# Filter work and sums of x squared on TensorE ahead of h, x normalised during the modulation, two first blocks interleaved

## The chip, the cores and the metric

One Trainium2 chip, eight cores, one program on all of them. Cores 0 to 3 are one die, cores 4 to 7 the other. Six cores take 171 latent tokens each (cores 0 to 5), two take 128 context tokens each. The time of a run is that of its slowest core, in microseconds (us).

## The reference

One layer of a hybrid backbone and a final norm, all in 32-bit floats. What matters here is its first part:

```
mod = silu(c) @ w_ada + b_ada                    # 6 x 1024 values
h   = rmsnorm(x, n1) * (1 + sc1) + sh1           # sh1, sc1: the first 2 x 1024 of mod
u   = h @ w_in                                   # Hyena, FNet, RG-LRU, gates
h2  = sin(f*(sin(f*(feats @ fw1 + fb1)) @ fw2 + fb2));  k = (h2 @ fw3) * decay
k   = k * rsqrt(sum(k*k) + eps);  kf = rfft(k)   # Hyena filters: need neither x nor c
```

Behind it come long convolutions by FFT, a Fourier mixer, two-way recurrent scans, gated merging and a SwiGLU feed-forward part.

## The kernel before

Every core computes the projections that need all 1,024 tokens for itself, as 16 blocks of 128 channels ("blk") and 4 half-width blocks for the Fourier mixer ("fn"), in the order blk 0 to 7, fn 0 to 3, blk 8 to 15. A block is a 1024x1024 by 1024x128 product. h and the weights are split into a high and a low float32r part, so a block is 48 products of 128x512 (three partial products, `split_product`, for 8 slices k of the input channels and 2 halves of the tokens). The weight tiles, 512 KB each, come through a ring of four buffers (`raw`) on the DMA queue of SP, in the order of `STREAM`; SP waits for the user of tile n-4 before it asks for tile n. ScalarE rounds a tile to its high part ("low" items, `split_high`), VectorE subtracts (`split_low`).

`first_half()` returns one list of items, PH1, and each engine walks through that list and does its own share of every item, so the list sets the order on all engines. In the list stand, beside the blocks:

- `rms`, `rstd`: ScalarE squares the 8 slices of x, VectorE adds them up, TensorE sums over partitions with a matrix of ones, ScalarE takes the root, VectorE inverts (L1181, L1450, L909, L1187, L1377).
- `ada` j: tile j of w_ada (48 of them). VectorE multiplies it by the row of silu(c) and sums along the row (L1464). The first 16 tiles give shift and scale of h and stand ahead of `h`.
- `h`: for each slice VectorE scales x (L1481), ScalarE adds the shift and rounds (L1194), VectorE subtracts (L1476). Block 0 waits for each slice.
- The filters: `f0s`, `f1`, `f1s` are two layers of sines, `w3` splits the last weights, `taps` (unit u of 4, part 0 or 1) are 8 products of 128x512 on TensorE (L901, L902), multiplied by the decay on VectorE (L1357); `sq`, `sr`, `ss` are squares, row sums and column sums of the taps; `kb` inverts the norm; `bf` q (16 of them) is a butterfly on VectorE (L187 to L199), and `K` q is its DFT on TensorE (L944, 8 products of 128x256 in full float32, each of which the trace shows as two records).
- `rmsh`, `hown`: the same norm for the core's own tokens. `sp`: softplus of a parameter.

Before, `f0s` and `f1` stand among the first `ada` tiles, all other filter work stands behind `h`: `taps` of unit 0 beside block 2, `bf` 0 ahead of block 2, `K` 0 behind block 3, then one `K` behind each block, until `K` 15 behind the 19th. From block 3 on two `ada` tiles follow each block. When the list is done, GpSimd waits for the last stores and signals `first_over`; the second half starts with SP asking for `ident` and the stored blocks (L766, L739), behind the weight tiles `x2` and `ry` of the core's own projections (L984).

Of the kernel before, what the change touches and what calls it, by code (L numbers as in the profile page):

```python
# [305 lines left out]
MOD_TILES, MOD_FIRST, MOD_AFTER = 6 * KD, 2 * KD, 3  # L306
# [26 lines left out]

def first_half():

    blocks = BLOCKS
    s = [("rms", 0)]
    between = {1: [("rstd", 0)], 2: [("rstd", 1)], 4: [("f0s", 0), ("f1", 0)]}
    for j in range(MOD_FIRST):
        s += [("ada", j)] + between.get(j, [])  # L340
    s += [("h", 0), ("f1s", 0), ("w3", 0)]
    steps = 4 * len(UNITS)
    modulation = iter(range(MOD_FIRST, MOD_TILES))
    for n, block in enumerate(blocks):

        u, step = divmod(n - 1, 4)
        taps_due = n >= 1 and u < len(UNITS)
        s += [("low", x) for x in early_splits(n + 1)]
        if taps_due and step == 1:
            s += ([] if u else [("taps", u, 0)]) + [("taps", u, 1), ("sq", u, 0)]  # L350
        if n >= 4 and (n - 4) % 4 == 0 and (n - 4) // 4 < len(UNITS):
            s.append(("kb", (n - 4) // 4))
        if 0 <= n - 2 < steps:
            s.append(("bf", n - 2))
        if taps_due and step in (1, 2):
            s.append(("sr", u, step - 1))
        if taps_due and step == 0 and u:
            s.append(("taps", u, 0))

        after = [("K", n - 3)] if 0 <= n - 3 < steps else []  # L360
        tiles = [("ada", j) for _, j in zip(range(2 if n >= MOD_AFTER else 0), modulation)]
        if n == 8:
            s += after + tiles[:1]
            after, tiles = [], tiles[1:]
        if n == 9:
            s.append(("hown", 0))
        s.append(block)
        if n == 0:
            s.append(("rmsh", 0))
        s += [("low", x) for x in late_splits(n + 1)]  # L370
        if taps_due and step == 1:
            s.append(("sq", u, 1))
        if taps_due and step == 2:
            s.append(("ss", u))
        s += after
        if n in (7, 9, 11):
            s.append(("sp", (n - 7) // 2))
        s += tiles
    return s
# [65 lines left out]
def ring_orders():  # L445
    small, wide, a, b = [("f", 0, 0), ("f", 0, 1)], [], [], []
    for kind, i, *rest in PH1:
# [4 lines left out]
        if kind == "rms":  # L452
            small += [("rms", 0), ("rms", 1)]
# [32 lines left out]
def build_program(nc, dr):  # L486

    ctx = ExitStack()
    with ctx:
# [44 lines left out]
        shift0 = sb(st, "shift0", [P, KD])  # L534
        f_w1, f_w2 = sb(st, "f_w1", [FILT_EMB, P]), sb(st, "f_w2", [FILT_HID, P])
        f_vec, f_bias = sb(st, "f_vec", [P, 3]), sb(st, "f_bias", [P, 2])
        w_hi = [sb(st, f"w_hi{s}", [P, D], F32R) for s in range(2)]
        w_lo = [sb(st, f"w_lo{s}", [P, D], F32R) for s in range(2)]
# [3 lines left out]
        xsq = [temps1[:, 4 * s:4 * s + 4, :].rearrange("p a b -> p (a b)") for s in range(2)]  # L542
        xsq_sum = temps1[:, 8:12, :].rearrange("p a b -> p (a b)")
        rstd = ab1[:, 8:12, :].rearrange("p a b -> p (a b)")
# [57 lines left out]
        small_order, wide_order, a_order, b_order = ring_orders()  # L602
        SMALL = Ring(sem, "small", ps[4:8], small_order)
# [5 lines left out]
        filt_in, w3_in, decay_in = sem("filt_in"), sem("w3_in"), sem("decay_in")  # L609
        c_in, vec_in, const_in, halo_in = sem("c_in"), sem("vec_in"), sem("const_in"), sem("halo_in")  # L610
# [19 lines left out]
        xsq_made, xsq_used, xsq_summed = sem("xsq_made"), sem("xsq_used"), sem("xsq_summed")  # L630
# [58 lines left out]
        def _(sp):  # L689
# [15 lines left out]
            for k in range(KD):  # L705
                sp.dma_start(x_in[:, k, :], dr["x"][k]).then_inc(x_loaded[k], 16)
# [411 lines left out]
        def _(act):  # L1118
# [31 lines left out]
            for kind, i, *rest in PH1:  # L1150
# [22 lines left out]
                if kind == "sp" and i < 2:  # L1173
                    softplus_part(i)
# [646 lines left out]
```

## Time and profile before

| | us |
|---|---|
| median of 3 runs | 1026.26 |
| lowest, highest | 1024.46, 1052.26 |
| the profiled execution | 1021.47 |
| span of its slowest core (core 3) | 1019.7 |
| TensorE busy on core 3 | 911.1 (89%) |
| VectorE, ScalarE, GpSimd busy | 625.6, 298.7, 194.4 |

The profile shows one execution on the slowest core. Lines of the page's groups read: line, engine, operation, output<-inputs, shapes, count, then busy time and mean ns. A product in full float32 has two records, one in float32r has one. A TensorE clock of 1.0 is 2.4 GHz, 0.5 is 1.2 GHz.

### The profile page before, as it was taken

What the parts mean: (1) busy time and instruction counts of PE and PEld (TensorE: products, weight loads), DVE (VectorE), ACT (ScalarE), POOL (GpSimd) and SP (SyncE); (2) the same over time, 40 slices, a digit from 0 to 9 for tenths busy, and PEclk for the clock granted to TensorE, in tenths of its full rate; (3) what the DMA queues carried; (4) which work ended last, traced back from release to release, by engine and by line L of the source; (5) the groups of instructions that cost most, each with busy time, mean ns of one, the idle gap of its engine ahead of it and who ended that gap; (6) DMA issues with size and microseconds to landing.
All of it is one profiled execution on the core that took longest, in us unless ns stands there. A gap on an engine that the chain in (4) does not pass through costs nothing.

```text
span 1019.7 us, 11595 instructions; the slowest of 8 cores (994.0 to 1019.7 us)
## 1 busy us (share of the span) xinstructions
PE 911.1 (89%) x4380; PEld 769.9 (76%) x4380; DVE 625.6 (61%) x1052; ACT 298.7 (29%) x378; POOL 194.4 (19%) x209
## 2 busy tenths in 40 slices
PE   2238889999999979998999899999998998999994
PEld 0026567789897768886878778797766998999993
DVE  4888887798779988525659978679743522000002
ACT  5235121330331321214454615243475011000001
POOL 0000010010120010102442363841664000000000
PEclk9569788787889978887889878888898999999998
DMA  8691243345345343358615532238322675777772
GB/s 261 193 322 55 83 141 112 109 164 171 129 137 179 109 178 136 116 176 293 205 53 165 186 124 89 84 106 273 97 80 66 192 217 164 219 223 226 230 229 40
DMA packets 50365, 161.43 MB, mean 158 GB/s; under 512 B 6051, under 2 KB 10740, under 8 KB 49414
## 3 DMA queue, kind: packets, MB, share of 16 engines
q1 hardware_dynamic: 44454, 140.77, 44.5%
q0 software_dynamic: 5856, 19.93, 5.1%
q8 instruction: 35, 0.57, 0.3%
q14 instruction: 20, 0.16, 0.0%
HBM read 140.04 MB, written 20.63 MB: 158 GB/s over the span
## 4 chain that ended last, share of the span: by engine, by line
PE 60%; DVE 23%; DMA 6%; issue 4%; ACT 3%; POOL 2%; SPq 1%; DVEq 0%; ACTq 0%; POOLq 0%
PE ps L984 17%; PE ps L879 6%; PE ps L881 6%; PE ps L880 6%; PE ps L944 5%; PE ps L1108 5%; DMA raw<-in_weights 4%; PE ps L1021 4%; PE ps L1054 2%; DVE t_b L1607 2%; DVE ab L196 1%; DVE raw L1464 1%; PE ps L1044 1%; DVE spec L187 1%; DVE spec L190 1%
## 5 line engine op out<-in xcount | busy, mean ns | idle before, releaser
L879 PE MATMUL ps<-h_hi,w_hi 128*128 128x512 f32 x256 | 111.0, 434 | 23.5 <-DVE h_lo L1476 23.5
L984 PE MATMUL ps<-h,raw 128*128 128x171 f32 x704 | 108.0, 311 | 2.8 <-DVE h L1640 2.8
L881 PE MATMUL ps<-h_hi,w_lo 128*128 128x512 f32 x256 | 108.1, 422 | 0.0
L880 PE MATMUL ps<-h_lo,w_hi 128*128 128x512 f32 x256 | 108.0, 422 | 0.0
L984 PEld LDWEIGHTS ps<-h,raw 128*128 128x128 f32 x704 | 105.1, 192 | 3.4 <-issue 3.0
L984 PEld LDWEIGHTS ps<-h_own,raw 128*128 128x128 f32 x576 | 98.1, 216 | 4.5 <-issue 3.0
L984 PE MATMUL ps<-h_own,raw 128*128 128x171 f32 (+1 forms) x576 | 99.2, 341 | 2.5 <-ACT i_b L1266 1.6
L1655 DVE TENSOR_TENSOR acts<-acts,ps 128x171 f32<-128x171 f32 x22 | 7.3, 332 | 138.9 <-PE ps L984 138.9
L879 PEld LDWEIGHTS ps<-h_hi,w_hi 128*128 128x128 f32 x256 | 53.4, 209 | 40.1 <-issue 22.9
L831 POOL DMA_DIRECT2D scratch_u_s<-u_out x16 | 9.0, 561 | 332.5 <-DVE u_out L1518 332.5
L944 PE MATMUL ps<-ab,fwd 128*128 128x256 f32 x256 | 68.7, 431 | 0.0
L1021 PE MATMUL ps<-ab,fwd 128*128 128x256 f32 x256 | 68.3, 436 | 0.0
L1021 PEld LDWEIGHTS ps<-ab,fwd 128*128 128x128 f32 x256 | 56.7, 223 | 10.5 <-issue 0.3
L1054 PE MATMUL ps<-xr,r_mats 128*128 128x512 f32 x128 | 64.0, 659 | 0.0
L944 PEld LDWEIGHTS ps<-ab,fwd 128*128 128x128 f32 x256 | 56.0, 220 | 9.8
L881 PEld LDWEIGHTS ps<-h_hi,w_lo 128*128 128x128 f32 x256 | 53.3, 208 | 11.7
L880 PEld LDWEIGHTS ps<-h_lo,w_hi 128*128 128x128 f32 x256 | 53.4, 209 | 11.2
L1238 ACT ACTIVATE u_out<-ps,vec 128x1024 f32<-128x1024 f32 x16 | 19.3, 1203 | 145.5 <-PE ps L881 145.5
L1464 DVE SCALAR_TENSOR_TENSOR raw<-raw,c_row 128x1024 f32<-128x1024 f32 x48 | 57.1, 1220 | 7.1 <-DMA raw<-in_weights 6.5
L855 POOL TENSOR_TENSOR i_b<-i_b,xr 128x1024 f32<-128x1024 f32 x16 | 42.3, 2665 | 93.6 <-ACT i_b L1266 93.6
L1108 PE MATMUL ps<-acts,raw 128*128 128x171 f32 x352 | 54.3, 308 | 0.0
L1108 PEld LDWEIGHTS ps<-acts,raw 128*128 128x128 f32 x352 | 51.9, 190 | 0.0
(218 smaller groups left out, 1658.8 us busy)
## 6 DMA issues: line engine op xcount, KB each, us to landing
raw<-in_weights SPq DMA_DIRECT2D x194, 512.0 KB, 4.7
k_in<-scratch_k_s SPq DMA_DIRECT2D x36, 256.0 KB, 4.6
scratch_u_s<-u_out POOLq DMA_DIRECT2D x16, 512.0 KB, 3.9
scratch_k_s<-kst POOLq DMA_DIRECT2D x32, 256.0 KB, 6.6
x_in<-in_x SPq DMA_DIRECT2D x8, 512.0 KB, 10.6
u_in<-scratch_u_s SPq DMA_DIRECT2D x8, 512.0 KB, 5.9
xr<-scratch_u_s SPq DMA_DIRECT2D x8, 512.0 KB, 3.7
decay<-in_decay SPq DMA_DIRECT2D x2, 1024.0 KB, 12.2
```

What stands on the lines that cost most here:

```text
L855: own.loose(ptt(i_b[d][:], i_b[d][:], xr[i % 2][:], ALU.mult))
L879: mm(out, w_pair[0], x_pair[0], start=first, stop=False)
L880: mm(out, w_pair[0], x_pair[1], start=False, stop=False)
L881: return mm(out, w_pair[1], x_pair[0], start=False, stop=last)
L944: ins = mm(out, fwd[:, f, w, :], ab1[:, DFT_ROWS[f"{name}{f}"], :], start=m == 0, stop=m == len(terms) - 1)
L984: ins = mm(ring.place(u)[:, 0:width], w_at(k), x_at(k), start=k == 0, stop=k == count - 1)
L1021: ins = mm(B.place(u)[:, part * HC:(part + 1) * HC], fwd[:, f, w, :], ab[:, DFT_ROWS[f"{name}{f}"], :], start=m == 0, stop=m == len(terms) ...
L1054: mm(A.place(u), r_mats[:, w, :], xr[i % 2][:, BANK * t:BANK * (t + 1)], start=True, stop=True).then_inc(A.done_sem(u), 1)
L1108: ins = mm(ps[4 + m // 2][:, m % 2 * 256:m % 2 * 256 + OWN], raw[t % RAW][:, m * P:(m + 1) * P], acts[j % 3][:], start=j == 0 and m % 2 == ...
L1238: fn(u_out[w % U_OUT][:], WIDE.place((kind, i)), ACT.Identity, bias=vec[:, bias:bias + 1], scale=vec[:, mid:mid + 1]).then_inc(tap1_made, 1)
L1464: stt(tile, tile, 1.0, c_row[:], ALU.mult, ALU.mult, accum_out=mod[:, i:i + 1]).then_inc(ada_used, 1)
L1607: own(nc.vector.tensor_tensor_scan(t_b[d][:, step], a_b[d][:, step], i_b[d][:, step], vec[:, col:col + 1], ALU.mult, ALU.add))
```

## The change

It moves the filters' first unit and a half ahead of `h`, and changes how x is normalised and how the first 16 modulation tiles are used:

- The 8 squares of x are no longer added on VectorE. For each slice TensorE multiplies 8 pieces of the square (as 128x128 weights) with two columns of ones (item `xsq`), 64 products with two moving columns. The root and its inverse are taken on a column, spread out with a diagonal matrix (item `spread`, 8 products of 128x128), and VectorE multiplies x by the row (item `xhat`) while tiles load.
- The first 16 `ada` tiles go to TensorE: 8 products for each tile, the tile's pieces as weights, two copies of a column of silu(c) as the moving side: 128 products with two moving columns. The other 32 stay on VectorE, one behind each of blocks 1 to 13, then 4, 3, 3, 3, 3, 3.
- Ahead of `h` now stand `taps` of unit 0, `bf` 0 to 2, `K` 0 and 1, `ss` 0, `kb` 0, `rmsh` and (right ahead of block 0) half of `taps` 1. `K` q follows block q-2, so the last stands behind the 14th block.
- `h` is scale and shift in one VectorE operation, a rounding copy on ScalarE, a subtraction on VectorE.
- Blocks 0 and 1 are computed together, slice by slice.
- On SP, the filter's weights and decay come ahead of x, the DFT matrix between the halves of x.

The core of the diff:

```diff
+    s = [("f0s", 0), ("xsq", 0), ("f1", 0), ("xsq", 1), ("f1s", 0), ("xsq", 2), ("xsq", 3), ("w3", 0), ("xsq", 4)]
+    s += filter_before(0) + [("xsq", 5), ("xsq", 6), ("xsq", 7), ("rms", 0), ("spread", 0)] + ada(0, 1, 2, 3)
+    s += [("bf", 0)] + filter_behind(0) + filter_late(0) + [("xhat", 0)] + ada(4, 5, 6) + [("K", 0)]
+    s += filter_before(1) + [("bf", 1)] + filter_behind(1) + ada(7, 8, 9) + filter_late(1) + ada(10)
+    s += filter_before(2) + [("bf", 2)] + filter_behind(2) + filter_late(2) + ada(11, 12) + [("K", 1)]
+    s += ada(13, 14, 15) + [("rmsh", 0), ("pair", 0), ("modulated", 0), ("h", 0)]
...
+MOD_TILES_AT = [0] + [1] * 13 + [4, 3, 3, 3, 3, 3]
...
+                if kind == "xsq":
+                    pe.wait_ge(xsq_made, i + 1)
+                    for j in range(NL):
+                        ins = mm(rms_sums[:, 2 * j:2 * j + 2], xsq[i % 2][:, j * P:(j + 1) * P],
+                                 ones[:, 0:2], start=i == 0 and j == 0, stop=i == KD - 1 and j == NL - 1,
+                                 skip_group_check=True)
+                    ins.then_inc(xsq_used, 1)
+                if kind == "spread":
+                    pe.wait_ge(diag_made, 1)
+                    for j in range(NL):
+                        ins = mm(rms_row[:, j * P:(j + 1) * P], ones[:], rms_diag[:, j, :], start=True, stop=True)
+                if kind == "ada" and i < MOD_FIRST:
+                    raw_loaded(pe, t)
+                    for k in range(KD):
+                        ins = mm(mod_sums[:, 2 * i:2 * i + 2], raw[t % RAW][:, k * P:(k + 1) * P],
+                                 c_col[:, k, :], start=k == 0, stop=k == KD - 1)
+                    ins.then_inc(ada_used, 1)
...
+                if (kind, i) == ("blk", 0):
+                    for k in range(KD):
+                        pe.wait_ge(lo_made, k + 1)
+                        for n in range(2):
+                            ins = block_products(n, k)
...
-                        own(stt(x_in[:, k, :], x_in[:, k, :], norm_a[:, k:k + 1], rstd, ALU.mult, ALU.mult))
+                    own(ts(x_in[:, k, :], x_in[:, k, :], norm_a[:, k:k + 1], mod[:, k:k + 1], ALU.mult, ALU.add))
```

TensorE before, from the start of the program (`taps,f_w` is the first filter layer, `temps,ones` the sum of squares, `h_hi,w_hi` the first product of block 0):

```order
L876 MATMUL ps<-taps,f_w 128x512 x2
L909 MATMUL ps<-temps,ones 128x512 x2
L889 MATMUL ps<-taps,f_w 128x512 x2
L879 MATMUL ps<-h_hi,w_hi 128x512
L880 MATMUL ps<-h_lo,w_hi 128x512
```

TensorE now, over the same stretch, from the last `taps` product of unit 0 on (`ones,u_out` are sums of squares, `c_col,raw` are `ada` tiles, `ab,fwd` is a `K`, `tap_sum,ones` an `ss`):

```order
L935 MATMUL ps<-w_parts,h_lo 128x512
L942 MATMUL ps<-ones,u_out 128x2 x24
L950 MATMUL ps<-rms_diag,ones 128x128 x8
L965 MATMUL ps<-c_col,raw 128x2 x56
L994 MATMUL ps<-ab,fwd 128x256 x8
L965 MATMUL ps<-c_col,raw 128x2 x24
L973 MATMUL ps<-tap_sum,ones 128x256 x2
L965 MATMUL ps<-c_col,raw 128x2 x24
L994 MATMUL ps<-ab,fwd 128x256 x8
L965 MATMUL ps<-c_col,raw 128x2 x24
```

Where 6 products led to block 0, all of these now stand in front of it on the same engine, after 40 sums of squares and 16 `taps` products.

ScalarE now, at the start (`u_out<-x_in` squares a slice of x, `taps<-taps` are the sines, `w_parts` belongs to `w3`, `tap_sq` is `sq`):

```order
L1222 ACTIVATE taps<-taps 128x1024
L1236 ACTIVATE u_out<-x_in 128x1024
L1190 ACTIVATE taps<-ps,f_bias,f_vec 128x512 x2
L1236 ACTIVATE u_out<-x_in 128x1024
L1227 ACTIVATE taps<-taps 128x1024
L1228 ACTIVATE h_hi<-taps 128x1024
L1236 ACTIVATE u_out<-x_in 128x1024 x2
L1218 ACTIVATE w_parts<-tap_sq 128x2048
L1236 ACTIVATE u_out<-x_in 128x1024
L1213 ACTIVATE tap_sq<-taps 128x2048
L1236 ACTIVATE u_out<-x_in 128x1024 x3
```

Before, all 8 squares stood in one row ahead of the sines; now the last three stand behind `tap_sq`, which needs the finished taps of unit 0.

## Rows read from the trace of the kernel before

**Rows 1.** Cores: span and mean granted TensorE clock.

```profile
core 3: 1019.7 us, clock 0.862
core 4: 994.0 us, clock 0.915
```

**Rows 2.** Windows, core 3: length, PE, PEld, DVE, ACT, POOL, PEclk, DMA, GB/s.

```profile
25.00:50.00 25.00, 5.90 (x7) 1.50 (x5) 23.24 (x28) 5.60 (x7) 0.00 (x0) 0.61 0.66 196
160.00:200.00 40.00, 40.00 (x136) 29.92 (x135) 33.35 (x58) 7.71 (x9) 4.49 (x7) 0.79 0.44 135
```

**Rows 3.** Timeline, core 3 (start, us, engine, line): last `ada` tile ahead of h, first product.

```profile
59.01 1.23 DVE L1464 SCALAR_TENSOR_TENSOR raw<-raw,c_row 128x1024 f32<-128x1024 f32 x1 [2.63 <-DMA raw<-in_weights]
...
66.50 0.76 PE L879 MATMUL ps<-h_hi,w_hi 128*128 128x512 f32 x1 [19.86 <-DVE h_lo L1476]
```

**Rows 4.** Timeline, core 4, TensorE: an `ss`, its two-column products, a `K`.

```profile
355.03 2.05 PE L923 MATMUL ps<-tap_sum,ones 128*128 128x256 f32 x4 [5.51 <-DVE tap_sum L1394]
356.87 1.71 PE L927 MATMUL ps<-ones,tap_sum 128*128 128x2 f32 x8
358.44 5.23 PE L944 MATMUL ps<-ab,fwd 128*128 128x256 f32 x16
```

**Rows 5.** Timeline, core 3, TensorE: two-column products again, next `K`.

```profile
219.12 1.11 PE L927 MATMUL ps<-ones,tap_sum 128*128 128x2 f32 x8
220.09 5.26 PE L944 MATMUL ps<-ab,fwd 128*128 128x256 f32 x19
```

**Rows 6.** Windows around those products: core 4, then core 3.

```profile
356.90:358.40 1.50, 1.50 (x9) 1.50 (x8) 1.46 (x2) 0.00 (x0) 0.00 (x0) 0.50 0.00 0
...
219.00:220.20 1.20, 1.20 (x11) 1.16 (x10) 0.95 (x1) 1.17 (x2) 0.00 (x0) 0.81 0.00 0
```

**Rows 7.** Timeline, core 3: steps of the filter chain.

```profile
10.28 1.45 ACT L1136 ACTIVATE taps<-ps,f_bias,f_vec 128x512 f32<-128x512 f32 x2
...
37.06 0.69 DVE L1412 TENSOR_SCALAR taps<-taps 128x1024 f32<-128x1024 f32 x1
...
46.68 0.78 ACT L1136 ACTIVATE taps<-ps,f_bias,f_vec 128x512 f32<-128x512 f32 x1 [0.85 <-PE ps L889]
...
84.22 0.68 DVE L1412 TENSOR_SCALAR taps<-taps 128x1024 f32<-128x1024 f32 x1
...
96.77 2.29 DVE L1503 TENSOR_TENSOR w_parts<-tap_sq,w_parts 64x2048 fp32r<-64x2048 f32 x1 [2.04 <-ACT w_parts L1162]
```

**Rows 8.** Timeline, core 3, TensorE: half of a `taps` unit, first and last product.

```profile
107.21 0.76 PE L901 MATMUL ps<-w_parts,h_hi 128*128 128x512 f32 x1 [4.27 <-DVE taps L1357]
...
112.25 0.79 PE L902 MATMUL ps<-w_parts,h_lo 64*128 64x512 f32 x1
```

**Rows 9.** Lines by form, 0 to 450 us, core 3: `sq`, squares of x.

```profile
L1157 ACT ACTIVATE tap_sq<-taps 128x2048 f32<-128x2048 f32 x8 | 15.3, 1910 | 29.2 <-DVEq L1368 26.7 <-DVE tap_sum L1394 2.5
...
L1181 ACT ACTIVATE temps<-x_in 128x1024 f32<-128x1024 f32 x8 | 8.3, 1056 | 1.8 <-DVEq L1452 1.0 <-DMA x_in<-in_x 0.7
```

**Rows 10.** Timeline, core 3: ScalarE takes the 4th, 19th and 20th block.

```profile
136.76 1.21 ACT L1238 ACTIVATE u_out<-ps,vec 128x1024 f32<-128x1024 f32 x1 [7.13 <-PE ps L881]
...
426.42 1.20 ACT L1238 ACTIVATE u_out<-ps,vec 128x1024 f32<-128x1024 f32 x1 [11.27 <-PE ps L881]
...
443.22 1.20 ACT L1238 ACTIVATE u_out<-ps,vec 128x1024 f32<-128x1024 f32 x1 [12.01 <-PE ps L881]
```

**Rows 11.** Chain that ended last, core 3 (start, us): one `K`.

```profile
392.71 4.20 PE ps L944 x16
```

**Rows 12.** Timeline, core 3: the seam between the halves (TensorE, VectorE, SP).

```profile
442.95 14.33 PE L984 MATMUL ps<-h_own,raw 128*128 128x173 f32 x80
...
447.18 1.28 DVE L1518 SCALAR_TENSOR_TENSOR u_out<-ps,vec,u_out 128x1023 f32<-128x1023 f32 x1
...
455.20 1.01 SPq L766 DMA_DIRECT2D ident<-in_ident  x1
```

**Rows 13.** Page, DMA issues: weight tiles, KB, us to landing.

```profile
raw<-in_weights SPq DMA_DIRECT2D x194, 512.0 KB, 4.7
```

More of the change, by code:

```diff
@@ L331, in late_splits, with filter_before @@
     return [s for s in SPLITS_OF[BLOCKS[n]] if SPLIT_USE[s - 2] == BLOCKS[n - 1]]
-def first_half():
[L336 to L341, printed above, removed]
-    steps = 4 * len(UNITS)
+def filter_before(q):
+    u, r = divmod(q, 4)
+    if r == 0:
+        return ([("taps", 0, 0)] if u == 0 else []) + [("taps", u, 1), ("sq", u, 0)]
+    return [("kb", u)] if r == 2 else []
@@ L343, in first_half @@
     modulation = iter(range(MOD_FIRST, MOD_TILES))
-    for n, block in enumerate(blocks):
-        u, step = divmod(n - 1, 4)
-        taps_due = n >= 1 and u < len(UNITS)
+    for n, block in enumerate(BLOCKS):
+        q = n + STEPS_AHEAD
         s += [("low", x) for x in early_splits(n + 1)]
[L349 to L365, printed above, removed]
-            s.append(("hown", 0))
[L367 to L378, printed above, removed]
@@ L379, in first_half @@
+        if q < steps:
+            s += filter_before(q) + [("bf", q)] + filter_behind(q)
+        s.append(block)
+        s += [("low", x) for x in late_splits(n + 1)]
+        if q < steps:
+            s += filter_late(q)
+        if q - 1 < steps:
+            s.append(("K", q - 1))
+        if n == 13:
+            s.append(("hown", 0))
+        if n in (14, 15, 16):
+            s.append(("sp", n - 14))
+        s += [("ada", j) for _, j in zip(range(MOD_TILES_AT[n]), modulation)]
     return s
@@ L881, in split_product, with block_products @@
                 return mm(out, w_pair[1], x_pair[0], start=False, stop=last)
+            def block_products(i, k):
+                s = SPLITS_OF["blk", i][0] % 2
+                for t in range(2):
+                    cols = slice(BANK * t, BANK * (t + 1))
+                    ins = split_product(WIDE.place(("blk", i))[:, cols],
+                                        [part[s][:, k * P:(k + 1) * P] for part in (w_hi, w_lo)],
+                                        [h[:, k, cols] for h in (h_hi, h_lo)], k == 0, k == KD - 1)
+                return ins
             for kind, i, *rest in PH1:
@@ L1372, in norm_scale @@
                         vec[:, V_N1 + first:V_N1 + first + KD], ALU.add, ALU.mult))
-            def invert_half(t):
-                SMALL.taken(dve, ("rms", t))
-                half = rstd[:, BANK * t:BANK * (t + 1)]
-                own(nc.vector.reciprocal(half, half))
             def split_low(s):
@@ L1795 @@
             "c_row": np.broadcast_to(cond.reshape(1, D), (P, D)),
+            "c_col": np.broadcast_to(columns(cond)[:, :, None], (P, KD, 2)),
             "vec": np.concatenate(table + [first, reset, columns(inside)], axis=1),
```

180 lines of the change are left out of this document (102 added, 78 removed).

## The prediction

> **What bounds the kernel now.** I read the cores first: core 3 is the slowest with 1019.7 us at a mean granted clock of 0.862, core 4 on the other die needs 994.0 us at 0.915 [rows 1]. The sum below is made for core 3 and its execution of 1021.47 us, which is 4.8 us under the median shown. About 2% (20 us) is what a measurement of this kernel can tell from no change.
>
> Then the windows of core 3. From 25 to 50 us TensorE has 5.90 us of work and VectorE 23.24; from 160 to 200 it is the other way round, TensorE full and the granted clock 0.79 [rows 2]. So the kernel has a head in which VectorE works and TensorE mostly idles, and then a long stretch in which TensorE sets the pace. The timeline shows the border: VectorE ends the last modulation tile at 60.24, and the first product of block 0 starts at 66.50, after 19.86 us in which TensorE had nothing [rows 3]. The change fills this head. What it is worth is therefore (a) how much of the later TensorE work goes into the head, less (b) how much later block 0 starts. Everything in the head is now a chain through TensorE, so (b) needs the price of the new products.
>
> **Price of a product with two moving columns.** The kernel before has four such products in a row, in float32 with 128x128 weights, as the new ones. On core 4 they take from 356.87 to 358.44, 0.39 us each, at a granted clock of 0.50 [rows 4, 6]: TensorE had idled 5.51 us, and the clock had not risen by the end of them. On core 3, right behind dense work, they take from 219.12 to 220.09, 0.24 us each, at 0.81 [rows 5, 6]. These are my two bounds. In the head TensorE stands idle between short pieces of work, which is the state of core 4's row, so I take 0.39.
>
> **The start of block 0.**
> - Filter chain to the split weights: ScalarE has taken the first layer at 11.7. First sine to second take is 37.06 to 47.46, 10.4 us; second sine to split weights is 84.22 to 99.06, 14.8 us [rows 7]. In between now stand a square (1.06 [rows 9]) and eight products (3.1). That is 41.1. TensorE must first finish the sums of slices up to 4, which I put at 2 us: 43.
> - `taps` of unit 0, 16 products: at most 0.72 us each ((112.25 - 107.21) / 7) [rows 8], at least the 0.26 of a block's product (below), so 4 to 12 us; I take 9, since that row is the same product. With VectorE's last piece: 53.
> - `sq`, 1.9 us [rows 9], now stands ahead of the last three squares on ScalarE. Those, with three times eight products behind the first square, 10.4: 65.4.
> - Root, inverse, diagonal matrix: 2, from the 1.23 of a VectorE pass of that width [rows 3]. `spread`, 8 products of 128 columns, lies between 0.24 and the 0.36 of a 173-column product (14.33 / 40 [rows 12]): 3. Now 70.5.
> - 16 modulation tiles: 128 x 0.39 = 50 us (31 at 0.24). Two `K` among them at 5.2 (a `K` behind a cold stretch [rows 4]; 4.2 warm [rows 11]), `ss` 2.05 [rows 4]: 62.5 together. Now 133.
> - From the last tile to the first product: 60.24 to 66.50 before, 6.3 [rows 3]. One weight split more, one pass cheaper: 6.5. **Block 0 starts at 140**, not at 66.5. VectorE's normalising of x, butterflies and row sums lie beside this chain; if it were the later engine, block 0 would come later still. The tiles' transfers (4.7 us to landing [rows 13], four buffers) are hidden behind 3.1 us of products for each tile.
>
> **From there to the end of the blocks.** Before, ScalarE takes the 4th block at 136.76 and the last at 443.22: 306.5 us for 12 blocks, 4 half-width blocks, 16 `K`, 3 `taps` units, 4 `ss` [rows 10]. A block and a `K` are 443.22 - 426.42 = 16.8, a `K` 4.2 [rows 11], so a block 12.6 (0.26 for each of 48 products). Now this stretch has 4 blocks more (+50.4), two `K` less (-8.4), half a `taps` unit less (-4), an `ss` less (-2): 342.5. VectorE has one modulation tile less behind most blocks, so some waits of TensorE for it may go (0 to -10, I take -4); the first products run at the low clock (+3). About 342. **The blocks end at 140 + 342 = 482**, 39 us later than 443.2. Interleaving blocks 0 and 1 is in this: both go at TensorE's pace instead of the 20 us that VectorE's slices set for block 0 alone.
>
> **The seam to the second half.** Now three tiles of w_ada stand behind the last block on VectorE, and the ring has four buffers. Before, SP asked for `ident` at 455.20, 12.0 after 443.22, and the projections ran without a gap from 442.95 [rows 12]. Now the second, third and fourth weight tiles of the projections can only be asked for as these three are used. In the times of before: VectorE ends with the block at 448.46 [rows 12], then 1.23 for each tile [rows 3]: 449.7, 450.9, 452.1, each landing 4.7 later [rows 13]. At 2.87 us for each projection (14.33 / 5) the fourth ends near 463, and SP gets to `ident` there instead of at 455.2. I take +7 (0 if the order of the loads were otherwise, 8 by this count).
>
> **Sum.** 1021.5 + 39 + 7 = 1067. What moves out of the block stretch (`K`, `taps`, `ss`, some 16 us) and the slow start of block 0 that goes are far less than the 73 us by which block 0 is late. I put it at 1066, with 1050 to 1085 as this case's own range (`taps` at either bound -5/+3, a clock that stays up behind each `K` -8, `K` at the low clock throughout +6, seam -7).
>
> **The rivals.**
> 1. *Two-column products at the price of core 3's row.* If 0.24 holds in the head, the modulation costs 31 instead of 50, the sums of squares that count (32 products) 8 instead of 12.5, `K` 4.2: block 0 at about 114, blocks at 456, 1021.5 + 13 + 7 = 1041. For it speaks that from 70 us on TensorE has work without a gap; against it that on core 4 the clock stayed at 0.50 as long as these products ran. A page of the Trainium skill would have the time come out this way: "TensorE: Matmul & The Clock Gate", section "LDWEIGHTS (loading the stationary operand)", has a weight load cost by its columns, about 107 ns for 128, whatever the moving side. With two loads for each product an estimate is 0.21 us, 27 us for the 16 tiles, and about 1038 in all; the rows show 0.39 at 1.2 GHz and 0.24 at the 0.81 clock, so they differ from it where the clock is low.
> 2. *Not slower: die 0 keeps its clock.* Core 3 lost 25.7 us to core 4 at the lower clock [rows 1]. If the dense stretch, coming later, ran on die 0 as on die 1, rival 1 would end at 1041 - 26 = 1015. It decides only if rival 1 holds too; with block 0 at 140 the same gives 1041. Against it: the dense stretch is no thinner than before.
> 3. *Clearly faster.* That needs block 0 at some 75 us or less. The 16 tiles alone cost 31 us at the cheap bound and cannot start before 60, so I see no way to it but an error in the chain.
>
> **How the numbers follow.** The forecast 0.60; rival 1 0.25; rival 2 0.12; rival 3 0.03. The forecast's range lies above 1046.8 (2% over 1026.3) throughout; of rival 1 (1030 to 1052) I count 0.10 as slower, 0.15 as no change; rival 2 is no change. So slower 0.70, same 0.27, faster 0.03. The range 1034 to 1082 leaves out most of rival 2 and the far end of the forecast.
>
> **What would show it.** In the profile after: the first product of `h_hi,w_hi` near 140 us (114 for rival 1); the products of L965 and L942 about 0.39 us apart at a granted clock of 0.5 (0.24 if not); the three late squares behind `tap_sq` near 55 us; the last block about 342 us behind the first product; `ident` some 19 us behind the last block instead of 12. The prediction is wrong if the two-column products run in a stream well under 0.24 us, or if the stretch behind block 0 shrinks by far more than the work that was taken out of it.

## The result, and the profile after

The changed kernel takes 1065.6 us (median of 4 runs, 1059.0 to 1074.9); the kernel before, run beside it, 1038.9 us (1024.5 to 1052.3). The ratio is 1.0371, 95% interval 1.022 to 1.0522: slower. (In some runs the cores of one die had a lower clock; the ratio leaves those out, so it is larger than that of the medians.) The forecast was 1066 us, slower. The median lies where it was put, but, as shown below, two steps of the sum missed by some 20 and 9 us in opposite directions.

The profiled execution took 1059.0 us. Its slowest core is core 5. Its mean clock is above the 0.862 of core 3 in [rows 1], though by less than the figures say: for the first 100 us of core 5 the profile lists 1.00, where the products ran at the pace of 0.50 (below). From 150 to 990 us it is 0.90, on core 3 before 0.87:

```profile
core 3: 1043.3 us, clock 0.928
core 4: 1051.6 us, clock 0.891
core 5: 1057.2 us, clock 0.903
```

TensorE's timeline on core 5 shows the head (start, length, engine, line; each float32 product counts as two in the x). It answers to [rows 3 to 8]:

```profile
45.31 0.77 PE L934 MATMUL ps<-w_parts,h_hi 128*128 128x512 f32 x1
...
56.14 0.79 PE L935 MATMUL ps<-w_parts,h_lo 64*128 64x512 f32 x1
60.78 10.40 PE L942 MATMUL ps<-ones,u_out 128*128 128x2 f32 x48 [3.85 <-ACT u_out L1236]
73.04 3.78 PE L950 MATMUL ps<-rms_diag,ones 128*128 128x128 f32 x16 [1.85 <-DVE rms_diag L1495]
76.61 23.89 PE L965 MATMUL ps<-c_col,raw 128*128 128x2 f32 x112
100.37 6.61 PE L994 MATMUL ps<-ab,fwd 128*128 128x256 f32 x16
106.81 7.62 PE L965 MATMUL ps<-c_col,raw 128*128 128x2 f32 x48
114.29 2.05 PE L973 MATMUL ps<-tap_sum,ones 128*128 128x256 f32 x4
116.14 10.24 PE L965 MATMUL ps<-c_col,raw 128*128 128x2 f32 x48
126.24 5.63 PE L994 MATMUL ps<-ab,fwd 128*128 128x256 f32 x16
131.71 5.42 PE L965 MATMUL ps<-c_col,raw 128*128 128x2 f32 x48
136.99 4.27 PE L956 MATMUL ps<-u_out,ones 128*128 128x173 f32 x16
...
149.32 0.76 PE L903 MATMUL ps<-h_hi,w_hi 128*128 128x512 f32 x1 [4.83 <-DVE h_lo L1530]
```

From 45 us on TensorE works almost without a gap, and block 0 begins at 149.3 us, 83 us later than in [rows 3]. The sixteen modulation tiles (L965) take 47.2 us of it.

What stands between the last tile (137.1) and block 0 is seen on ScalarE and VectorE (same core):

```profile
133.27 0.78 ACT L1253 ACTIVATE u_out<-h_own 128x692 f32<-128x692 f32 x1
141.29 0.41 ACT L1256 ACTIVATE norm_h<-ps,eps 128x173 f32<-128x173 f32 x1 [7.25 <-PE ps L956]
141.60 1.99 ACT L1204 ACTIVATE w_hi<-raw 128x1024 fp32r<-128x1024 f32 x2
...
142.68 1.22 DVE L1430 TENSOR_TENSOR w_lo<-raw,w_hi 128x1024 fp32r<-128x1024 f32 x1 [16.40 <-ACT w_hi L1204]
```

ScalarE splits the first weights only after the root for the own tokens (`norm_h`), and that root waits for TensorE's product L956, which stands behind all sixteen tiles.

The end of the blocks and the seam, to set beside [rows 10, 12]: in the timeline of core 5, ScalarE's take of the last block and SP's load of `ident`:

```profile
469.41 1.20 ACT L1291 ACTIVATE u_out<-ps,vec 128x1024 f32<-128x1024 f32 x1 [9.85 <-PE ps L905]
...
489.85 0.43 SPq L790 DMA_DIRECT2D ident<-in_ident  x1
```

and in the waits, what SP waited for between 465 and 492 us (total, times, longest):

```profile
SPq L719 <- DVE raw L1514: 19.3, 6, 8.4
```

The last block comes 26.2 us later than before (443.2), `ident` 20.4 us behind it instead of 12.0, the rest 3 us longer: 1057.2 against 1019.7 in all. On the other cores block 0 begins at 142 to 149 us and `ident` follows the last block by 19 to 24. Core 3, for which the sum was made, ends at 1043.3.

### The profile page after: what moved, and what is told of

Same layout as the page of the kernel before. It is cut to its first block, busy times and chain, and to the rows that moved or that the text cites. A ratio compares the mean times of both kernels' runs of the same rounds, so it can differ in the third digit from the quotient of the medians.

```text
span 1057.2 us, 12346 instructions; the slowest of 8 cores (1036.7 to 1057.2 us)
## 1 busy us (share of the span) xinstructions
PE 975.5 (92%) x4776; PEld 838.1 (79%) x4776; DVE 597.3 (57%) x1020; ACT 296.2 (28%) x377; POOL 194.6 (18%) x209
## 4 chain that ended last, share of the span: by engine, by line
PE 67%; DVE 19%; DMA 6%; issue 3%; ACT 2%; POOL 2%; SPq 1%; DVEq 0%; ACTq 0%; POOLq 0%
PE ps L1038 23%; PE ps L903 5%; PE ps L904 5%; PE ps L905 5%; PE ps L1162 5%; PE ps L994 5%; PE ps L965 4%; DMA raw<-in_weights 3%; PE ps L1108 2%; PE ps L942 2%; PE ps L1075 2%; DVE tap_sum L1442 2%; DVE temps L1586 1%; DVE t_b L1656 1%; DVE temps L1587 1%
## 5 line engine op out<-in xcount | busy, mean ns | idle before, releaser
L903 PE MATMUL ps<-h_hi,w_hi 128*128 128x512 f32 x256 | 104.5, 408 | 8.8 <-DVE h_lo L1530 4.8
L1038 PE MATMUL ps<-h_own,raw 128*128 128x171 f32 (+1 forms) x576 | 105.4, 355 | 7.2 <-DMA raw<-in_weights 7.2
L1038 PEld LDWEIGHTS ps<-h_own,raw 128*128 128x128 f32 x576 | 103.9, 226 | 9.8 <-issue 5.2
L904 PE MATMUL ps<-h_lo,w_hi 128*128 128x512 f32 x256 | 102.2, 399 | 0.0
L905 PE MATMUL ps<-h_hi,w_lo 128*128 128x512 f32 x256 | 102.0, 398 | 0.0
L1075 PE MATMUL ps<-ab,fwd 128*128 128x256 f32 x256 | 66.5, 428 | 0.3 <-DVE vt L1608 0.3
L903 PEld LDWEIGHTS ps<-h_hi,w_hi 128*128 128x128 f32 x256 | 49.2, 192 | 21.9 <-issue 11.1
L994 PE MATMUL ps<-ab,fwd 128*128 128x256 f32 x256 | 65.2, 413 | 0.2 <-DVE taps L1410 0.2
L1075 PEld LDWEIGHTS ps<-ab,fwd 128*128 128x128 f32 x256 | 55.4, 218 | 10.3 <-issue 0.6
L994 PEld LDWEIGHTS ps<-ab,fwd 128*128 128x128 f32 x256 | 53.1, 210 | 9.0 <-issue 0.5
L905 PEld LDWEIGHTS ps<-h_hi,w_lo 128*128 128x128 f32 x256 | 49.2, 192 | 11.6
L849 POOL DMA_DIRECT2D scratch_k_s<-kst x40 | 27.9, 698 | 146.8 <-ACT kst L1278 146.8
L1108 PEld LDWEIGHTS ps<-xr,r_mats 128*128 128x128 f32 x128 | 27.6, 217 | 33.2 <-issue 32.4
```

Of the source, the lines that this page charges most:

```text
L849: pool.dma_start(dst.rearrange("f p c -> p f c"), k).then_inc(kst_stored[at % KST], 16)
L903: mm(out, w_pair[0], x_pair[0], start=first, stop=False)
L904: mm(out, w_pair[0], x_pair[1], start=False, stop=False)
L905: return mm(out, w_pair[1], x_pair[0], start=False, stop=last)
L994: ins = mm(out, fwd[:, f, w, :], ab1[:, DFT_ROWS[f"{name}{f}"], :], start=m == 0, stop=m == len(terms) - 1)
L1038: ins = mm(ring.place(u)[:, 0:width], w_at(k), x_at(k), start=k == 0, stop=k == count - 1)
```

## The experiments

Each is compared with the kernel before, run beside it on the same chip (its medians there were 1019.0 to 1037.5 us); stages are read from the profile. A core's granted clock shifts by several per cent from run to run and from core to core, so stages are compared on cores of like clock.

### One of eight products of each modulation tile (e1_one_of_eight)

```
-                    for k in range(KD):
+                    for k in range(1):
                         ins = mm(mod_sums[...], raw[t % RAW][...], c_col[:, k, :],
-                                 start=k == 0, stop=k == KD - 1)
+                                 start=True, stop=True)
```

> The changed kernel, but of each of the first sixteen modulation tiles TensorE multiplies only the first of eight parts: 16 narrow products stay of 128, and the modulation is left out to seven eighths. Everything else, its order and its loads, is the same. Theory (the narrow products, at .43 us each while the granted clock is at its low level, are the largest piece of the late start): about 41 us of TensorE's work in the head goes, of 47.2 us on that line before 150 us. Not all of it comes back, because the filter chain on VectorE is next in line: with the second butterfly step of the chain ended near 114 us, low parts, modulation and the first h behind it, block 0 should begin at 120 to 124 us instead of 149, and the kernel end some 25 us sooner, near 1035 us in a run like the profiled 1059. Rival (the filter work moved ahead is what makes block 0 late, and the narrow products only fill time in which TensorE would wait for the filter chain): block 0 stays at 140 us or later, and the end moves by under 8 us.

Measured: block 0 at 123.5 to 129.1 us (128.4 on core 5), the last block at 446.4 instead of 469.4, 1040.8 us in all instead of 1059.0 (the fastest of three runs). TensorE now waits for others in the head (core 5):

```profile
82.78 0.59 PE L965 MATMUL ps<-c_col,raw 128*128 128x2 f32 x2 [4.40 <-DMA raw<-in_weights]
...
101.48 2.04 PE L973 MATMUL ps<-tap_sum,ones 128*128 128x256 f32 x4 [7.74 <-DVE tap_sum L1442]
...
115.86 4.48 PE L956 MATMUL ps<-u_out,ones 128*128 128x173 f32 x16 [4.43 <-ACT u_out L1253]
```

The products are worth 21 us at block 0 and 23 at the last block, a little under the 25 expected; the end moves by 18. Their other 20 us are covered by loads, the filter's sums and the sums for the own tokens, which are next in line.

### The filter's steps out of the head again (e7_filter_back)

```
-STEPS_AHEAD = 3
+STEPS_AHEAD = -1
...
-    s += filter_before(0) + [("xsq", 5), ("xsq", 6), ("xsq", 7), ("rms", 0), ("spread", 0)] + ada(0, 1, 2, 3)
...
+    s += [("xsq", 5), ("xsq", 6), ("xsq", 7), ("rms", 0), ("spread", 0)] + ada(0, 1, 2, 3) + [("xhat", 0)]
+    s += ada(*range(4, 16)) + [("rmsh", 0), ("pair", 0), ("modulated", 0), ("h", 0)]
```

> The changed kernel with the filter's taps, squares, butterfly steps and K products taken out of the head again and spread over the blocks from the second on; the sums of squares, the first sixteen modulation tiles on TensorE and the two blocks together stay as changed. Theory (the head is TensorE's chain, and the filter work ahead pays there at the low clock what it saves later): late squares follow the early ones directly (10.4 us, to 56 us), root and spread to 62, sixteen tiles of 8 products at .43 us to 116, sums for the own tokens 4.3, h 5: block 0 at 125 to 129 instead of 149. The blocks take 320 us of the profiled run plus 14 to 16 for the work they get back: last block at 460 to 466 instead of 469, so the end moves by -9 to -3 us. Rival (the filter work ahead does pay: the blocks of the changed kernel take 320 us and not 377 us as before because of it): block 0 at 127 but the last block near 500, and the kernel slower by 30 us.

Measured: block 0 at 124.1 to 128.2 us, as expected; but the last block on core 5 at 477.0, 352 us behind it and not 335. The ratio to the kernel before is 1.049 (1.0406 to 1.0574), a little above the changed kernel's. The window of the blocks on core 5 (length, busy time of PE, PEld, DVE, ACT, POOL, clock, DMA share, GB/s), of the changed kernel:

```profile
149.00:470.00 321.00, 300.81 (x1444) 247.19 (x1444) 245.97 (x414) 83.81 (x97) 35.23 (x55) 0.95 0.39 136
```

and of this one:

```profile
125.00:477.00 352.00, 326.71 (x1504) 264.14 (x1504) 279.73 (x477) 89.91 (x104) 38.46 (x60) 0.93 0.40 126
```

In it TensorE waits 22.9 us for VectorE's `tap_sum`, against 13.8 in the changed kernel. The outcome lies between the two theories, and both missed. (On cores 0 to 3, whose mean clock was .865 to .910, the last block came at 485 to 496, near the rival's 500; they are left out here.) The work put back costs 26 us of TensorE (partly at a lower clock) and 9 of waiting, against 24 us that the head gets shorter. So, with the modulation left on TensorE, the filter work ahead pays about 8 us at like clock; it is the one half of the change that gives something back.

### Both cuts at once (e9_both)

The edits of the last two together.

> The changed kernel with both cuts of the first group at once: one of eight parts of each of the first sixteen modulation tiles multiplied (the modulation is left out to seven eighths), and the filter's steps out of the head and behind the first two blocks. Alone they brought block 0 from 149 to 126 and to 125 us. Theory (the two stand beside each other: with the products gone the filter chain is next, with the filter gone the products, so the whole is more than the parts): sums of squares to 56 us, root and spread to 62, seven us of products, sums for the own tokens 4, split weights and h 6 to 8: block 0 at 78 to 84 us, held in part by the loads of 16 tiles and two weights, which begin to drain only when the sums are done. What is left over the 65 us of before is the sums of squares on TensorE, whose eighth ends 25 us later than VectorE's sums did. Rival (the two parts add up, 23 and 24 us, and something else is in the head): block 0 at 100 us or later.

Measured (one run): block 0 at 100.2 to 102.1 us. The number is the rival's, and the expectation missed by 20. TensorE's timeline (core 1) shows what was left out:

```profile
56.97 3.79 PE L947 MATMUL ps<-rms_diag,ones 128*128 128x128 f32 x16 [1.85 <-DVE rms_diag L1492]
60.55 1.71 PE L962 MATMUL ps<-c_col,raw 128*128 128x2 f32 x8
65.05 0.59 PE L962 MATMUL ps<-c_col,raw 128*128 128x2 f32 x2 [2.80 <-DMA raw<-in_weights]
...
84.38 0.58 PE L962 MATMUL ps<-c_col,raw 128*128 128x2 f32 x2 [1.22 <-DMA raw<-in_weights]
88.51 4.95 PE L953 MATMUL ps<-u_out,ones 128*128 128x173 f32 x16 [3.54 <-ACT u_out L1250]
```

Only four tiles fit in the ring, so four lie ready when the sums of squares end, and the other twelve are loaded only then: 24 us, from 61 to 85. Behind them come the own tokens. The head's third piece is thus that the loads lie still while TensorE sums the squares (DMA share 0.01 from 40 to 50 us, 0.00 from there to 61).

### Wide products between the narrow ones (e5_wide)

```
+            def wide(bank, count):
+                for _ in range(count):
+                    mm(ps[bank][:, 0:256], ones[:], warm[:], start=True, stop=True)
...
                     ins.then_inc(ada_used, 1)
+                    wide(2, 2)
```

> The changed kernel plus products that nobody reads: 12 of 128x256 with f32 operands on TensorE before its first sums, then two behind each of the eight column sums of x squared and two behind each of the sixteen modulation tiles. Nothing is left out. Theory (the first rival of the prediction in its other half: the narrow products are dear because the clock is at its low level, and it is low because TensorE did little but narrow products before): with the wide ones between, the granted clock rises, the narrow products of the sixteen tiles fall from .43 to .22 us each, the taps from .72 to .36 us a product. That gives back 11 + 2 + 5 us in the tiles, 5.5 in the taps, 5 in the late squares; the 32 wide ones between the tiles cost .43 us each at the full clock, 13.6 us. Block 0 at 130 to 140 instead of 149, the end 9 to 19 us sooner. Rival (the price of a narrow product does not hang on what stands between): each stays at .43 us, the 32 wide ones cost .85 us each, 27 us, and block 0 begins at 175 or later.

Measured: block 0 at 160.7 to 179.0 us, ratio 1.0593 (1.056 to 1.0627). Three windows and a few rows of core 2:

```profile
92.10:117.60 25.50, 25.50 (x101) 23.76 (x100) 17.48 (x25) 1.44 (x1) 0.00 (x0) 0.50 0.33 103
121.90:124.50 2.60, 2.60 (x21) 2.52 (x20) 0.00 (x0) 0.63 (x2) 1.30 (x2) 1.00 0.54 187
128.30:133.30 5.00, 5.00 (x21) 4.73 (x20) 0.00 (x0) 0.00 (x0) 0.00 (x0) 0.50 0.38 136
```

```profile
92.05 3.41 PE L973 MATMUL ps<-c_col,raw 128*128 128x2 f32 x16
95.32 2.05 PE L919 MATMUL ps<-warm,ones 128*128 128x256 f32 x4
...
117.65 4.40 PE L1003 MATMUL ps<-ab,fwd 128*128 128x256 f32 x16
121.89 1.84 PE L973 MATMUL ps<-c_col,raw 128*128 128x2 f32 x16
123.59 1.11 PE L919 MATMUL ps<-warm,ones 128*128 128x256 f32 x4
```

A tile takes 3.41 us at a granted clock of 0.50 (1.2 GHz) and 1.84 at 1.00 (2.4 GHz), so the price does follow the clock, as the theory says. But with wide products between, and TensorE never idle, the clock stood at 1.00 behind the spread and behind `K`, and fell back while the tiles ran. On the later cores the outcome is the rival's (175 or later), for a reason that neither text had: what was put in between did not hold the clock up.

### The tiles of the seam (e2_seam, e8_spread), and the changed kernel again (a0_again)

```
-MOD_TILES_AT = [0] + [1] * 13 + [4, 3, 3, 3, 3, 3]
+MOD_TILES_AT = [0] + [1] * 13 + [5, 4, 4, 4, 2, 0]      (e2_seam)
+MOD_TILES_AT = [0, 0] + [2] * 16 + [0, 0]               (e8_spread)
```

> The changed kernel with the last modulation tiles moved up by a few blocks: behind the blocks from the fourteenth on stand 5, 4, 4, 4, 2 and 0 of them instead of 4, 3, 3, 3, 3 and 3. Theory (with three tiles behind the last block, the stream of weights and behind it the load of the identity for the transposes come 8 us later than before): the identity is issued 12 us behind the last block instead of 20.4, the transposes follow, and the end comes 7 to 9 us sooner. Rival (the load of the identity is late for another cause, as the store of the last block or the x2 tiles, or what waits for it has slack): the identity's issue moves by under 3 us, or the end by under 3 us.

> The changed kernel with the 32 late modulation tiles spread as evenly as before the change: two behind each block from the third to the eighteenth, none behind the last two, instead of one behind each of thirteen blocks and 19 behind the last six. Moving the three tiles away from the last block alone (5, 4, 4, 4, 2, 0) brought the identity's load from 20 to 13 us behind the last block, but the last six blocks then stood 11 to 16 us apart instead of 11 to 15 and the last block came 8 us later, so that nothing was left. Theory (the price is that of the crowd: more than two tiles and a split tile in one block's time pass the four slots of the weight stream slower than TensorE works; two per block fit, as the filter's blocks of 14 to 18 us leave room): the last six blocks 11 to 12 us apart, the last one at 455 to 462 us for a block 0 at 142 to 149, the identity 12 to 13 us behind it, the end 12 to 18 us sooner than the changed kernel of this group. Rival (each tile costs its own time wherever it stands, as VectorE is then late with the outputs of the blocks): the blocks in the middle come later by as much as the last ones gain, and the end moves by under 5 us.

> The changed kernel once more, beside the three others of this group. All theories: block 0 begins at 142 to 150 us, the last block is taken at 462 to 470, the identity is issued 20 to 24 us behind it, the kernel 2 to 5% slower than before.

Measured, a0_again: block 0 at 142.8 to 149.4, the last block at 462.7 to 471.0, `ident` 21 to 24 behind it, ratio 1.0356 (1.0267 to 1.0444).

e2_seam, core 5: `ident` 13.3 us behind the last block, but that block at 478.2, 8.8 later than in the changed kernel: from 400 us on TensorE waits 8.3 us for `w_lo` instead of 3.9, and its clock is 0.85 instead of 0.95. Nothing is gained; the four runs took 1056.3 to 1138.2. Half of the theory held, and the price had only moved.

e8_spread, core 5, ScalarE's last take and SP's load:

```profile
453.98 1.21 ACT L1291 ACTIVATE u_out<-ps,vec 128x1024 f32<-128x1024 f32 x1 [6.76 <-PE ps L905]
465.04 1.20 ACT L1291 ACTIVATE u_out<-ps,vec 128x1024 f32<-128x1024 f32 x1 [9.85 <-PE ps L905]
...
477.23 0.33 SPq L790 DMA_DIRECT2D ident<-in_ident  x1
```

Now `ident` is 12.2 us behind the last block, that block comes no later than in a0_again (465.0), and the last five stand 11.06 us apart; the blocks in the middle are 1 to 4 us later. On cores 0 to 5 the last block comes 2.7 us sooner to 4.6 later than in a0_again. So on these cores the seam's 8 us come from tiles crowded behind the last blocks: still crowded a few blocks sooner they cost the same there, two per block cost next to nothing. The theory held for the seam and the last blocks; its 12 to 18 us were too many. Cores 2 to 5 end at 1031 to 1040 us, those of a0_again at 1041 to 1053, at like clock (.93 to .94 and .92 to .93 from 150 to 990 us); cores 0 and 1, at .93 in both, end 4 us sooner. In the time of the slowest core none of it shows: cores 6 and 7, at a clock of .86 from 150 to 450 us and not .96, took the last block 22 and 19 us later, and the four runs took 1061.5 to 1078.1, where three of a0_again's four took 1054.7 to 1057.4. What lowered that clock is open.

### The first two blocks together, on the kernel before (b1_pair)

```
+                    for k in range(KD):
+                        pe.wait_ge(lo_made, k + 1)
+                        for n in range(2):
...
+                            ins = block_products(n, k)
...
-                    split_high(1)
+                        if k == 0:
+                            split_high(1)
```

> The kernel before, with one part of the change alone: the first two blocks run together, each part of h multiplied into both. Theory (the pair closes TensorE's waits for h, but what stands behind it was not waiting for TensorE): the six waits of .9 us between the parts of h go, and the two blocks end near 91 us instead of 97; the filter's taps behind them wait for the split weights of w3, which VectorE finishes near 97.7 us as before, so block 2 comes at the same time, 124 to 126 us, and the kernel takes the time of before within 2 us. Rival (TensorE's time is what counts all the way): block 2 and the end come 5 to 6 us sooner.

Measured: on core 3 the pair ends at 91.3 us, the taps start at 98.1, block 2 is taken at 126.8; cores 2 and 3 (clock .909) end at 998 and 996 us, as cores 4 and 5 of the kernel before do at .915 and .933. So the pair alone gives nothing: TensorE waits behind it instead of in it. The runs gave a ratio of 1.0119 (1.0031 to 1.0206); the slowest core there ran at .849, and whether the 1% is the edit's stays open.

### The modulation back on VectorE (c3_vector, c4_tiles_first)

```
-MOD_TILES_AT = [0] + [1] * 13 + [4, 3, 3, 3, 3, 3]
-STEPS_AHEAD = 3
+MOD_TILES_AT = [0, 0, 0] + [2] * 16 + [0]
+STEPS_AHEAD = -1
...
-                if kind == "ada" and i < MOD_FIRST:        (TensorE)
-                        ins = mm(mod_sums[:, 2 * i:2 * i + 2], raw[...], c_col[:, k, :], ...)
...
-                    if i < MOD_FIRST:                      (VectorE)
-                        continue
...
+    s += [("rms", 0), ("spread", 0)] + ada(0, 1, 2) + [("w3", 0)] + ada(3, 4) + [("xhat", 0)]      (c3_vector)
...
+    s += [("f1s", 0), ("xsq", 5), ("xsq", 6)] + ada(4, 5, 6) + [("w3", 0), ("xsq", 7)] + ada(7, 8, 9)      (c4)
```

Both also take the filter's steps out of the head and load x ahead of the filter's weights.

> The change without its expensive half: the sums of squares on TensorE, x normalised early and the first two blocks together stay; the first sixteen modulation tiles are on VectorE again, w3 is loaded behind the third of them and its split weights are made in the head, the filter's steps begin behind the first two blocks, and the late modulation tiles stand two behind each block from the fourth on, as before. Theory (what makes the changed kernel late is the chain of TensorE in the head; what the kernel before loses between 83 and 125 us is TensorE's wait for w3's split weights and for VectorE): the sixteen tiles end with their loads, some 4 us later than before for w3's 1 MB, block 0 begins at 66 to 70 us; the pair ends near 93, the taps follow at once, block 2 is taken near 112 to 116 us instead of 125; the last block at 405 to 412 us on a core whose last block came at 419 before: 8 to 14 us under the kernel before. Rival (VectorE is full in the head: tiles, normalising and w3 together come out later than the loads): block 0 at 75 or later and no gain over the kernel before.

> As the last of the second group (modulation of the first sixteen tiles on VectorE, sums of squares on TensorE, first two blocks together, w3's split weights in the head), but with VectorE's modulation tiles ahead of the root of the sums in its order. There they stood behind it: the sums of squares on TensorE ended at 55 us, the first tile began at 57, and the loads lay still from 25 to 50 us. Theory (the order in VectorE's queue made that kernel late, and TensorE's sums of squares at the low clock, 3.5 us for each part of x that lands in 2.2, are the last piece of the changed kernel's head): tiles as they land from 28 us, ten of them before the root at 55; four more, 9.1 us of normalising, two more, h: block 0 at 76 to 81 us instead of 103; the last block 357 us behind it as there, at 433 to 440 on a core with the clock near .91, the kernel 20 to 27 us sooner than that one and still 8 to 20 us over the kernel before. Rival (the blocks of that kernel are slow for a reason of their own, or VectorE is full): block 0 at 90 or later.

c3_vector missed: block 0 at 101.4 to 103.3, ratio 1.0459 (1.0348 to 1.0571). TensorE's sums and VectorE's first tile on core 6:

```profile
34.42 20.64 PE L939 MATMUL ps<-ones,u_out 128*128 128x2 f32 x96 [3.38 <-ACT u_out L1223]
...
55.64 1.23 DVE L1481 TENSOR_TENSOR rms_diag<-ident_rms,rms_col 128x1024 f32<-128x1024 f32 x1
56.78 1.22 DVE L1495 SCALAR_TENSOR_TENSOR raw<-raw,c_row 128x1024 f32<-128x1024 f32 x1
```

The sums of squares end at 55 us even with nothing of the filter between them, and the tiles, though loaded, stand behind their root in VectorE's order. (In the kernel before the first tile is worked on at 24 us.) With the tiles ahead of the root, c4_tiles_first has its first tile at 31.5 and block 0 at 77.5 to 79.1 us; the last block comes at 434.5 to 436.2 on cores 4 to 7 (clock .904 to .919), inside the forecast of 433 to 440. Ratio 1.0053 (0.9949 to 1.0158), 5 us over the kernel before where 8 to 20 were expected: nearly the whole loss is gone.

### VectorE's sums of squared taps a step sooner (c5_sums_sooner, b2_sums_sooner)

```
+        if taps_due and step == 2:
+            s.append(("sr", u, 1))
         if 0 <= n - 2 < steps:
             s.append(("bf", n - 2))
-        if taps_due and step in (1, 2):
-            s.append(("sr", u, step - 1))
+        if taps_due and step == 1:
+            s.append(("sr", u, 0))
...
+        s += after
         if taps_due and step == 2:
             s.append(("ss", u))
-        s += after
```

(for b2_sums_sooner, where `after` is the `K`; in c5_sums_sooner the same order on c4_tiles_first)

> The last kernel of the third group (modulation of the first sixteen tiles on VectorE and first in its order, sums of squares on TensorE, first two blocks together) with one more edit: VectorE sums a unit's second squares ahead of the butterfly step that stood in front of them, and TensorE's product of these sums stands behind the K products of its step, not ahead. There TensorE waited three times for these sums, 27.6 us on core 6 between 78 and 440 us, the longest 12.9. Theory (the wait lies on the path of the blocks, as TensorE has no other cover): 5.6 us of butterfly step and 4.2 us of K products come off each of the two long waits and all of the short one, so 18 to 24 us go: the last block 335 to 340 us behind the first product instead of 357, on a core with the clock near .91 at 413 to 419 us, and the kernel 1 to 2% under the kernel before. Rival (VectorE is full between 100 and 200 us, and what it does sooner for the sums it does later for the outputs of the blocks and the split weights): the last block under 6 us sooner.

> The kernel before with the same edit alone: the unit's second squares are summed ahead of the butterfly step, and TensorE's product of the sums stands behind the K products. There TensorE waits three times for these sums, 12.0 us on core 4 in all, the longest 5.5. Theory (the wait lies on the path of the blocks): the three waits go, the last block comes 8 to 12 us sooner, the kernel is 1% faster than before. Rival (VectorE is full): under 4 us. Against the kernel of the same edit on the changed head it tells whether anything of the change is worth keeping.

TensorE's waits for these sums, core 6, c4_tiles_first (78 to 437 us):

```profile
PE ps L961 <- DVE tap_sum L1429: 27.6, 3, 12.9
```

and c5_sums_sooner (79 to 416 us):

```profile
PE ps L963 <- DVE tap_sum L1431: 7.2, 2, 3.8
```

c5_sums_sooner: the last block 335 to 336 us behind the first product on cores 6 and 7 (339 to 344 on die 0, 350 and 355 on cores 4 and 5 at .867) instead of 357; 0.9984 (0.9957 to 1.0011), the time of the kernel before and not 1 to 2% under it. b2_sums_sooner: the waits are gone (TensorE waits for no `tap_sum` on cores 3 and 6), the last block comes at 400.7 us on core 6, 336 us behind the first product instead of 354 on core 4 of the kernel before; 0.9917 (0.9887 to 0.9948). That is the lowest ratio of all these kernels, and it holds nothing of the change. In both traces the second half, from `ident` on, takes 568 to 591 us (core 6 of b2_sums_sooner at a clock of 0.86 to 0.90), against 555 to 565 in the trace of the kernel before, which was slower beside them too (median 1037.5). So of the 18 us between the two traces the ratio shows some 9; how the rest divides stays open.

## Why the forecast was right, and where it was not

**The head.** Split weights of w3: forecast 41.1, measured 42.0. Taps: 9 us from 43, ending at 53; measured 11.6 from 45.3 (0.72 us a product throughout, the dear bound), ending at 57.7. Late squares and sums to 65.4; measured 71.2: the delay of the taps, and 10.4 us for the 24 products alone, where 10.4 had held the first square, too. Spread done at 70.5; measured 76.6. Sixteen tiles, two `K` and an `ss` at 62.5; measured 60.5. Per product 0.39 was taken; 0.43 came in the first 56, 0.32 in the next 24, 0.43 again, and 0.23 in the last 24. That is rival 1's price for a fifth of the products only. In this run the profile lists the clock as 1.00 up to about 100 us; the same products at the same pace stand at 0.50 on core 0 of this run (80 to 96 us) and in e5_wide, so the first stretch is read as the low level.

Behind both prices, 0.43 and 0.23, stands, as the rows read, the weight load: loads fill the stretch from 131.8 to 137 us (PEld busy 5.20 of 5.20). The Trainium skill, "TensorE: Matmul & The Clock Gate", section "LDWEIGHTS (loading the stationary operand)", has about 107 ns for 128 columns. For these products, of two loads each, at the granted clock of 1.00 (131.8 to 137 us) the trace agrees: 5.42 us for 48 loads is 113 ns. At 0.50 it does not: 3.41 us for 16 is 213 ns.

**The step from the last tile to block 0** failed: 6.5 us was taken over from the kernel before, 12.2 were measured. The sums for the own tokens (4.3 us of TensorE), which the changed order puts ahead of the weight splits in ScalarE's queue, had been left out: a term of the sum that stood at nothing. With the taps' delay this makes block 0 begin at 149 and not at 140. The Trainium skill, "Perfetto Trace Analysis", section "Per-instruction lifecycle: what the profiler-reported window actually captures", has ScalarE and VectorE take their instructions strictly in order; `w_hi` right behind `norm_h` at 141.6 us agrees.

**From block 0 to the end of the blocks** the forecast of 342 us failed too; 320.1 were measured. The difference in work was right, the base was not: 342 is 34.7 us less than the 376.7 that core 3 took before. Windows of the kernel before, core 3 and then core 4, show why core 3 was a poor base:

```profile
150.00:250.00 100.00, 99.93 (x416) 81.28 (x415) 84.91 (x157) 21.95 (x27) 10.98 (x17) 0.79 0.47 153
250.00:350.00 100.00, 100.00 (x514) 84.32 (x513) 80.23 (x151) 26.59 (x31) 12.17 (x19) 0.89 0.41 141
```

```profile
150.00:250.00 100.00, 97.02 (x486) 79.66 (x485) 87.96 (x166) 22.33 (x28) 10.98 (x17) 0.97 0.49 151
250.00:350.00 100.00, 99.52 (x506) 81.68 (x504) 92.10 (x166) 31.27 (x37) 14.12 (x22) 1.00 0.50 160
```

Core 4 took 354.2 us from its first product to its last block. Less 34.7 is 319.5, within 1 us of what core 5 of the changed kernel shows at a clock of 0.95; its eight cores took 318 to 320 us. The last blocks stand 11.1 us apart, where 12.6 had been taken for a block from core 3. So rival 2's mechanism, a dense stretch that keeps its clock, came with the late start of the forecast, and it is worth 22 us. It also met the prediction's own sign of being wrong: the stretch shrank by 56.6 us, the work taken out was 34.7. Why the clock of die 0 stayed up is not shown. Every core of a0_again, e1_one_of_eight and e5_wide took 316 to 322 us as well, while with the filter work back in the blocks (e7, e9, c3, c4) some cores took 350 to 359 and others 361 to 373; against a simple rule, e8's cores 6 and 7 lost their clock with the filter ahead. The first two blocks go at TensorE's pace as said: 23 us from the first product to the take of block 0 at 172.5.

**The seam**: +7 forecast, +8.4 measured, with `ident` 20.4 us behind the last block instead of some 19. The cause named, SP behind VectorE's use of the late tiles, is in the row of SP's wait; e8_spread removes it.

**The sum**, 1067, stands against 1059.0 of the profiled run: +9 at block 0, -22 in the blocks, +1.4 in the seam, +3 behind it. The other runs were slower than the profiled one, which brought the median to 1065.6; that the median and the forecast agree so closely is in part chance. So is the core: core 3, for which the sum was made, ended at 1043.3, as its blocks took 317.6 us and the part behind `ident` 556.6 instead of 564.5; core 5 took its place. What the experiments show without it is the cause: the late start of block 0. With one product in eight left (e1_one_of_eight), block 0 comes 21 us sooner and the last block 23. c4_tiles_first, which puts the modulation back on VectorE and ahead of the root and the filter back into the blocks, starts block 0 some 70 us sooner, takes 357 us for the blocks instead of 320, and is even with the kernel before within its interval.

## What to carry to other kernels

An idle engine in a head is not free room: this head was already paced by loads and by VectorE, and 47 us of two-column products put in their place became a chain of their own at the low clock. The slowest core before need not be the slowest after, so make the sum on a core at either clock. And before moving work between engines, read the longest wait of the busy engine: two instructions put in another order (b2_sums_sooner) gained 0.8% (0.5 to 1.1), where the whole change lost 3.7%.

## What was not expected of the hardware

TensorE busy without a gap does not mean a risen clock. In e5_wide it was busy throughout 92.1 to 117.6 us, with 256-column products between the narrow ones, at a granted clock of 0.50; behind a `K` the clock stood at 1.00 and then fell to 0.50 again with the engine still full. The same program did not even do the same on two cores: block 0 began at 160.7 us on core 0 and at 178.9 on core 2, as the clock was up for more tiles on the one than on the other.
